# Double-buffered projections: the next block's front emitted ahead of the current block's output tail

### What is the reference?

```python
shift, scale, gate = jnp.split(jax.nn.silu(c) @ ada_w + ada_b, 3, axis=-1)
h = rmsnorm(x, norm_g) * (1.0 + scale[:, None]) + shift[:, None]
proj = jnp.einsum('btd,de->bte', h, w_in)          # D=1024 -> 2056 | 1552 | 2176 columns
o_dn, dn_new = gated_delta_rule(dq, dk, dv, beta, g, dn_st)
o_dn = (rmsnorm(o_dn, dn_norm_g) * jax.nn.silu(z_dn)).reshape(B, T, DN_V)
o_gla, gla_new = gla_chunked(gq, gk, gv, lf, gla_st)
o_gla = (rmsnorm(o_gla, gla_norm_g) * jax.nn.silu(gz)).reshape(B, T, GLA_V)
o_rw, rw_new = rwkv7_scan(r, decay, k, v, kk, a, rw_st)   # then group norm, bonus, silu(rz)
x = x + gate[:, None] * jnp.einsum('bte,ed->btd', jnp.concatenate([o_dn, o_gla, o_rw], -1), w_out)
```

### Which lines change?

`proj` and `hT` get a second buffer each. `mixer_pass` computes the first front ahead of the loop. In each turn it puts the front of the next block (or of the sample block) into a closure, and the tail functions call it as their first statement, so that the next front is emitted between the core and the tail of the current block. `modall` moves from SBUF to DRAM: each of its six column groups is stored by DMA, and `modseg` is loaded from it by (broadcast) DMA where four matmuls and copies made it before.

```diff
+    modall = nc.dram_tensor("modall", [NS + 1, 3 * D], F32).ap()
-    hT = sb("hT", [128, 8, 128], BF16)
-    proj = sb("proj", [128, RW_W], F32)
+    HB = [sb("hT", [128, 8, 128], BF16), sb("hT1", [128, 8, 128], BF16)]
+    PB = [sb("proj", [128, RW_W], F32), sb("proj1", [128, RW_W], F32)]
+    hT = Ref(HB[0])
+    proj = Ref(PB[0])
+    k.pre_tail = None
...
+    def front_into(l, seg, wcols, cache, slot):
+        save = (proj.t, hT.t)
+        proj.t, hT.t = PB[slot], HB[slot]
+        front(l, seg, wcols, cache)
+        proj.t, hT.t = save
+
+    def run_pre_tail():
+        f = k.pre_tail
+        k.pre_tail = None
+        if f is not None:
+            f()
...
-        for seg in psegs:
-            front(l, seg, wcols, cache)
+        front_into(l, psegs[0], wcols, cache, 0)
+        for t, seg in enumerate(psegs):
+            proj.t, hT.t = PB[t % 2], HB[t % 2]
+            nxt = psegs[t + 1] if t + 1 < NT else sbatch
+            k.pre_tail = (lambda nxt=nxt, t=t: front_into(l, nxt, wcols, cache, (t + 1) % 2))
             core(l, seg)
+            run_pre_tail()
             post(seg)
-        front(l, sbatch, wcols, cache)
...
+        proj.t, hT.t = PB[NT % 2], HB[NT % 2]
+        batch_core(l)
...
     def extract_mod(lhsT, n, c0, ncols):
-        for j in range(ncols // 512):
-            b = k.bank()
-            k.mm(b[0:n, :], lhsT, modall[:, c0 + j * 512:c0 + (j + 1) * 512])
-            k.cp(modseg[0:n, j * 512:(j + 1) * 512], b[0:n, :])
+        if lhsT == "prompt":
+            k.dma(modseg[0:n, 0:ncols], bc(modall[NS:NS + 1, c0:c0 + ncols], [n, ncols]))
+        else:
+            k.dma(modseg[0:n, 0:ncols], modall[0:n, c0:c0 + ncols])
...
     def rms_gate_store(seg, nh, hd, gain, gate_in, col0, eps, src=None):
         kind, idx, n, row = seg
+        run_pre_tail()
...
     def rw_out(n, row, src, v_, rz, bsum, pc):
+        run_pre_tail()
```

More of the change, by code:

```diff
@@ L327, in memset, with __init__, __getitem__ @@
         self.e(eng, "memset", ap=ap, constant=val)
+class Ref:
+    def __init__(self, t):
+        self.t = t
+    def __getitem__(self, key):
+        return self.t[key]
 def v3(ap, a):
@@ L386, in build @@
     stage = [sb(f"stage{i}", [128, 1088], F32) for i in range(2)]
-    modall = sb("modall", [NS + 1, 3 * D], F32)
     modseg = sb("modseg", [128, 2 * D], F32)
@@ L411, in build @@
     if USE_R:
-        k.R.update(["CMR", "cq", "proj", "S_dn", "S_gla", "M_rw"] + [f"g{i}" for i in range(26)])
+        k.R.update(["CMR", "cq", "proj", "proj1", "S_dn", "S_gla", "M_rw"] + [f"g{i}" for i in range(26)])
     def cmat(i, r, c):
@@ L490, in seg_mod @@
         if kind == "sb":
-            extract_mod(CM[0:NS + 1, C_ID, 0:NS], NS, c0, ncols)
+            extract_mod("batch", NS, c0, ncols)
     def front(l, seg, wcols, cache=None):
@@ L612, in layer_mod @@
             gb = hT[0:NS + 1, :, :].rearrange("p a b -> p (a b)").bitcast(F32)
+            mo = hb[0:NS + 1, :].bitcast(F32)
             k.dma(gb, bc(ada_b[l:l + 1, cc * 512:(cc + 1) * 512], [NS + 1, 512]))
-            k.tt(modall[:, cc * 512:(cc + 1) * 512], b[0:NS + 1, :], gb, ALU.add)
-        k.dma(x_t[0:NS + 1, :], bc(norm_g[l:l + 1, :], [NS + 1, D]))
-        k.stt(modall[:, D:2 * D], modall[:, D:2 * D], 1.0, x_t[0:NS + 1, :], ALU.add, ALU.mult)
+            k.tt(mo, b[0:NS + 1, :], gb, ALU.add)
+            if cc in (2, 3):
+                k.dma(x_t[0:NS + 1, 0:512], bc(norm_g[l:l + 1, (cc - 2) * 512:(cc - 1) * 512], [NS + 1, 512]))
+                k.stt(mo, mo, 1.0, x_t[0:NS + 1, 0:512], ALU.add, ALU.mult)
+            k.dma(modall[:, cc * 512:(cc + 1) * 512], mo, q="pool")
     def softplus_parts(out, x, n, w, t1, t2):
@@ L631, in dn_phase @@
         k.ts(PC[:, 6280:6284], PC[:, 6280:6284], -1.0, ALU.mult)
-        extract_mod(CM[0:NS + 1, C_SELP, :], 128, 0, 2 * D)
+        extract_mod("prompt", 128, 0, 2 * D)
         k.memset(TL, 0.0)
@@ L647, in post @@
                 k.dma(p_dn[l].rearrange("h k v -> k h v"), S_dn[:], q="pool")
-        mixer_pass(l, DN_W, pre, dn_segment, post, batch_core=dn_batch if BATCH_S else None)
+        mixer_pass(l, DN_W, pre, dn_segment, post, batch_core=dn_batch)
     def dn_segment(l, seg):
@@ L903, in post @@
                 k.dma(p_gla[l].rearrange("(hp h2) k v -> (h2 k) hp v", h2=2), S_gla[:], q="pool")
-        mixer_pass(l, GLA_W, pre, gla_segment, post, batch_core=gla_batch if BATCH_S else None)
+        mixer_pass(l, GLA_W, pre, gla_segment, post, batch_core=gla_batch)
     def gla_segment(l, seg):
@@ L1086, in post @@
                 k.dma(srow, proj[n - 1:n, 0:1664])
-        mixer_pass(l, RW_W, pre, rw_segment, post, batch_core=rw_batch if BATCH_S else None)
+        mixer_pass(l, RW_W, pre, rw_segment, post, batch_core=rw_batch)
     def rw_segment(l, seg):
@@ L1374, in out_phase @@
             bload(PC[:, 0:D], final_norm_g[0:1, :], D)
-        extract_mod(CM[0:NS + 1, C_SELP, :], 128, 2 * D, D)
+        extract_mod("prompt", 128, 2 * D, D)
         for seg in psegs + [sbatch]:
```

### What does the profiler show before the change?

The page is one execution under the profiler, slowest core; times in us unless marked ns, Lnnn a source line. Parts: engine busy times, 40 slices in busy tenths (PEclk is TensorE's granted clock), DMA queues, the critical chain, the costliest instruction groups (busy, mean ns, idle before and its releaser), DMA issues.

```text
span 10636.1 us, 76048 instructions; the slowest of 8 cores (10611.5 to 10636.1 us)
## 1 busy us (share of the span) xinstructions
PE 5703.6 (54%) x22012; PEld 3974.9 (37%) x22012; DVE 4645.5 (44%) x8167; ACT 1921.8 (18%) x3294; POOL 217.3 (2%) x330
## 2 busy tenths in 40 slices
PE   4555554453666666643445555554536666666433
PEld 1333333231455555532113333332325555444311
DVE  1545455343544444442125545443434444444433
ACT  1222222131111111110012222212311111111100
POOL 0000000000000000000000000000000000000000
PEclk6555555666555555555665555555655555555556
DMA  3000000202000000002220000002020000000022
GB/s 103 12 8 12 12 8 13 79 20 75 4 5 5 4 5 4 5 15 76 82 88 11 12 8 12 12 21 71 20 71 5 4 5 4 6 5 4 18 80 65
DMA packets 177668, 285.46 MB, mean 27 GB/s; under 512 B 53801, under 2 KB 103785, under 8 KB 177102
## 3 DMA queue, kind: packets, MB, share of 16 engines
q1 hardware_dynamic: 155790, 211.17, 6.7%
q0 software_dynamic: 21472, 69.42, 1.8%
HBM read 211.32 MB, written 69.40 MB: 26 GB/s over the span
## 4 chain that ended last, share of the span: by engine, by line
PE 44%; DVE 26%; issue 11%; DMA 9%; ACT 8%; DVEq 1%; SPq 0%; POOL 0%; ACTq 0%; POOLq 0%
PE ps L269 44%; DVE g L269 18%; ACT L269 3%; ACT g L269 3%; DVE sm L269 3%; DVE cq L269 2%; DMA stage<-omix 2%; DMA stage<-w_in 1%; DMA stage<-ada_w 1%; DMA s_dn<-g 1%; DVE proj L269 1%; DVEq L162 1%; ACT sm L269 1%; DMA g<-st_rw 1%; ACT proj L269 1%
## 5 line engine op out<-in xcount | busy, mean ns | idle before, releaser
L269 PE MATMUL ps<-g 128*128 128x128 f32 (+3 forms) x9728 | 2362.4, 408 | 861.8 <-DVE g L269 739.7
L269 PEld LDWEIGHTS ps<-g 128*128 128x128 f32 (+2 forms) x9728 | 2149.2, 317 | 1035.9 <-issue 1033.7
L269 ACT CAST g<-ps 128x512 fp32r<-128x512 f32 (+3 forms) x900 | 495.0, 550 | 3555.8 <-PE ps L269 3241.4
L269 PE MATMUL ps<-CM,g 128*128 128x128 f32 (+3 forms) x1746 | 415.5, 401 | 1187.7 <-DVE g L269 1011.4
L269 PE MATMUL ps<-W,hT 128*128 128x512 bf16 (+6 forms) x3808 | 881.4, 398 | 261.5 <-DMA hT<-hts 227.7
L269 ACT ACT_TABLE_LOAD x514 | 659.5, 1283 | 1800.4 <-DVE sm L269 1151.4
L269 DVE CAST g<-ps 128x512 fp32r<-128x512 f32 (+4 forms) x962 | 606.6, 631 | 657.2 <-PE ps L269 651.7
L269 DVE TENSOR_TENSOR g<-g,ps 128x512 fp32r<-128x512 f32 x616 | 423.6, 688 | 896.5 <-PE ps L269 890.5
L269 PEld LDWEIGHTS ps<-CM,g 128*128 128x128 f32 (+3 forms) x1746 | 298.5, 211 | 1262.7 <-issue 1258.7
L269 PE MATMUL ps<-g,CMR 128*128 128x512 f32 (+2 forms) x930 | 496.0, 654 | 318.7 <-DVE g L269 308.0
L269 PEld LDWEIGHTS ps<-W,hT 128*128 128x128 bf16 (+1 forms) x3808 | 374.5, 111 | 775.4 <-issue 530.6
(11 more groups left out here) (146 smaller groups left out, 6347.3 us busy)
## 6 DMA issues: line engine op xcount, KB each, us to landing
stage<-ada_w SPq DMA_DIRECT2D x96, 256.0 KB, 2.7
omix<-g POOLq DMA_DIRECT2D x96, 256.0 KB, 2.3
stage<-w_in SPq DMA_DIRECT2D x32, 544.0 KB, 4.1
stage<-w_in SPq DMA_DIRECT2D x32, 514.0 KB, 4.2
x_t<-xp SPq DMA_DIRECT2D x32, 512.0 KB, 3.7
stage<-st_dn SPq DMA_DIRECT2D x64, 256.0 KB, 3.1
hT<-hts SPq DMA_DIRECT2D x64, 256.0 KB, 2.8
stage<-omix SPq DMA_DIRECT2D x32, 512.0 KB, 5.4
```

The costliest lines, as they stand in the source:

```text
L269: self.S.op(eng, lambda e: getattr(e, method)(**kw), reads, writes, desc)
```

### What were the times without the change?

| what | value |
|---|---|
| time, median of 3 | 10650.78 us (10649.42 to 10664.41) |
| profiled execution: its own time / span of the slowest core | 10638.03 us / 10636.1 us |
| busy: PE, DVE, ACT, POOL | 5703.6, 4645.5, 1921.8, 217.3 us |
| chain that ended last: PE, DVE, issue, DMA, ACT | 44%, 26%, 11%, 9%, 8% |
| granted TensorE clock, mean of the slowest core | 0.567 |
| granted clock, 200 to 1960 us (DeltaNet), 2100 to 2560 us (GLA), 2900 to 4900 us (RWKV) | 0.55, 0.63, 0.55 |
| a GLA block, from the first operation of one tail's norm on VectorE to the next | 2314.23 to 2340.42 us |
| RWKV tail on VectorE (copy of `PSO` to the last multiply) | 3252.42 to 3263.1 us |

### Did it help?

Change in run time: +2.5%.

| | before | after |
|---|---|---|
| time, median (lowest to highest), 8 runs each | 10650.57 us (10643.62 to 10664.41) | 10914.64 us (10903.92 to 10926.36) |
| ratio after / before, 95% interval | | 1.0246 [1.0235, 1.0257] |
| profiled execution: its own time / span of the slowest core | 10638.03 / 10636.1 us | 10911.12 / 10909.6 us |
| busy: PE, DVE, ACT | 5703.6, 4645.5, 1921.8 us | 5581.8, 4602.9, 1841.5 us |
| chain that ended last: PE, DVE, issue, DMA, ACT | 44%, 26%, 11%, 9%, 8% | 43%, 26%, 10%, 11%, 9% |

The kernel became 2.5% slower although every compute engine in the table was busy for less time. The chain's DMA share rose from 9% to 11%, which is the first sign of a store on the path.

What follows compares the result with a forecast made beforehand. The prediction took a serial chain on VectorE to bound the kernel at block boundaries. It summed 10651 + 190 (GLA) + 130 (RWKV) + 40 (DeltaNet) to about 11010 us and forecast 11000 us, range 10840 to 11120 us.

Steps and rivals of the forecast that it cites:

- GLA: GLA boundaries: the tail starts about when it now ends, whole shift paid, about 6 us x 32 = 190 us slower.
- RWKV: RWKV boundaries: tail ends near 3271, where the next core's VectorE work began near 3267; about 4 us x 32 = 130 us.
- DeltaNet: DeltaNet boundaries: 25.2 us only permuted, table load about -1.3 us, store about +3 us; net 0 to 2.6 us, about 40 us.
- The higher granted clock in the projection: DeltaNet boundary, within the faster case: with shorter table loads, it gains 5 us; chance of faster 0.04.
- The second buffers and the modulation by DRAM: Layer's modulation through DRAM: worth some 10 us either way; the second buffers got no term of their own.
- The rival: GLA and RWKV stay level, delayed tail hidden by next core's TensorE work; DeltaNet boundary gains 5 us; 10490 us, faster 0.04.

### Why was the prediction right?

The forecast was 11000 us (10840 to 11120), slower, from a tail that VectorE may start only after the next projection is copied. Measured: 10914.64 us against 10650.57 us.

**The main cause.** The change puts the PSUM copies of the next block's projection ahead of the current block's tail in VectorE's and ScalarE's queues. VectorE then waits for TensorE's projection matmuls and does the tail afterwards, while TensorE waits for the next core's operands (6.03 us at the GLA boundaries read). In GLA and RWKV the old order already ran the tail under these matmuls, so the change took an overlap away; in DeltaNet, where the projection has to wait for the norm on VectorE, there was no such overlap, and the change made none. Two runs bracket this. With the front emitted behind the tail again, and all else of the change kept, the kernel took 10642.04 us beside 10639.67 us of the kernel before. With only the copies moved behind the tail, and the norm and the matmuls left ahead of it, it took 10440.18 us: GLA and RWKV were back at their old periods, and DeltaNet was 6.2 us per block below its own, because the tail now ran under its projection. So the early copies are what costs, and the early norm and matmuls bring a gain in DeltaNet. The Trainium skill, "PSUM — Partial Sum Buffer", section "Engine vs sequencer instructions", says that the queues of ScalarE and VectorE are strictly first in, first out. This case's traces agree: in the changed kernel with tiles of its own for the tail, where no store is waited for, a copy of the next GLA core whose operand was ready at 2333.4 us started at 2338.96 us, behind the tail.

**The part of it that is the store, about half.** The tail writes its result to a tile that DeltaNet's and GLA's cores reuse in their first operations. With the tail directly ahead of the next core, the core waits until the store of that tile is done: 2.41 us at the DeltaNet boundary read, and 35.5 us at twelve GLA boundaries in a row, 4.38 us of them at a single one whose store was issued late. Over the whole trace these stores were waited for 64 times and 170.2 us after the change, and once and 1.2 us before it. With tiles of its own for the tail the changed kernel took 10767.65 us, 1.0119 of the kernel before instead of 1.0246, or some 135 us less. The rest is a balance: by the block periods of that run, GLA was 108 us and RWKV 58 us above the kernel before, and DeltaNet 56 us below it. So DeltaNet's loss in the changed kernel is all the store's, and that of GLA and RWKV is mostly the exposed tail. The store's wait is a consequence of the order as well: with the front behind the tail the store has the whole projection to finish in, and no store of `omix` was waited for in that run's trace.

**Term by term** (32 boundaries each). The three terms were forecast at 360 us together and measured at 257 us by the periods; the sizes of GLA and RWKV were too large by 43 and 66 us, and the forecast range was wide enough to take that:

- GLA, forecast about +6 us each, 190 us. Measured +4.6 us, 147 us. The tail did start about when it ended before, 6 us later. The size was taken from one boundary of the kernel before, where the next core waited 1.22 us for the store; in the whole trace this was the only one that did, and it was the one whose store GpSimd issued 2.1 us after the result instead of 0.6 us. After the change the core waited at all 12 boundaries of one stretch (35.5 us, 3.0 us each). The forecast took the 4.5 us from the tail's result to the next core's operation as the store's delay, the same before and after. But at the boundary ahead of it the kernel before took 4.8 us for this without waiting for a store, with the last copies of the projection and the core's first matmuls. After the change the store alone sets that time, and it is shorter: 3.0 us at one boundary read, 4.6 us at the one with the late issue.
- RWKV, forecast +4 us each, 130 us. Measured +2.0 us, 64 us. The missed step: the next core begins with twelve shift matmuls that need only the projection, and they now run under the tail. The forecast let VectorE begin the core near 3267 us in the kernel before, right behind the first of these matmuls; it began at 3268.61 us. Counted from the start of the projection's matmuls, the core's VectorE work began at 17.6 us before and at 20.8 us after, so 3.2 us later, and two waits of 0.44 us within the core went; the mean over all blocks is 2.0 us. In the kernel before VectorE waited 3.44 us for the first of them, and 0.44 us each for two of the following ones, and the pair of one-row matmuls took 2.07 us, at a granted clock of 0.50 (the lower of TensorE's two levels, 1.2 GHz) from 3265 to 3275 us. In the kernel after, the shift matmuls follow the projection directly, the granted clock was 0.92 from 3373.5 to 3379.5 us, the pair took 1.12 us, and VectorE waits for none of them at the boundary read. The mean of these one-row 512-column matmuls fell from 1109 to 720 ns over the whole program.
- DeltaNet, forecast 0 to 2.6 us each, about 40 us. Measured +1.1 and +1.8 us in the two layers, about 46 us. The parts were as forecast: the order only permutes 25 us; one square root finds its table loaded, so VectorE waits 0.40 us for it where it waited 1.68 us; the store wait came on top. With the tail's own tiles the period was 98.97 us, 1.7 us below before: 1.28 us of it are the table's, the rest was not taken apart. The higher granted clock in the projection, which the forecast had named as a possible gain, did not show: the 40 matmuls took 9.67 us after and 9.33 us before at the boundaries read.
- The second buffers and the modulation by DRAM; the forecast gave the modulation 10 us either way. With the front behind the tail again and both kept, the kernel measured 0.9999 [0.9989, 1.0009] of the kernel before, so nothing for the two together.

The Trainium skill, "ScalarE: Activation LUTs", section "What ACT_TABLE_LOAD costs", puts a switch at about 1283 ns for the load and 1380 ns for a drain. The load agrees with this case (1283 ns on average). The drain does not show here: VectorE's wait fell by 1.28 us when the load went, the load alone. Nor does it show where ScalarE had just been busy: in the kernel before, an activation ended at 999.43 us, the load of another table began at 999.44 us, and the next activation at 1000.74 us. The 64 loads fewer (514 to 450) are two per DeltaNet boundary, one in the tail and one at the next core's first SiLU. The second brought nothing at the boundaries read: from the core's first product to VectorE's copy of `TLS` it took 14.96 us in the kernel before and 14.97 us without the load, in the changed kernel with the tail's own tiles.

**The rival.** The forecast's strongest way to a faster kernel was that the next core's TensorE work hides the delayed tail in GLA and RWKV while DeltaNet gains 5 us per block, with 10490 us. The trace of the changed kernel shows why not: TensorE gets one transpose far in GLA, and twelve matmuls in RWKV, before it needs VectorE, which is in the tail.

What stays open: the last 32 us of the difference in span, at the starts and ends of passes and in the layer's preparation, were not taken apart.

### What carries over to other kernels?

Where engines take their instructions in the order of emission, moving a stage earlier moves its waits as well: move up the part that feeds an idle engine (here the matmuls), and leave the part that waits for it (here the copies from PSUM) behind the work that can fill the wait. Before a "prefetch" of this kind, look in the trace whether TensorE already runs ahead of the tail; in two of three passes here it did, and with the old order the second buffers bought nothing (0.9999). A store that still reads a tile is a hidden part of such a boundary: when the tile's next user comes closer, give the store's result a tile of its own (here 135 us). And read a wait from all its repetitions: the one GLA boundary of the kernel before that the forecast was read from was the only one of 32 with a wait for the store.

### What did the runs show of the hardware that was not expected?

The same short matmuls cost more or less by where they stood: the pair of one-row matmuls took 2.07 us at a granted clock of 0.50, after TensorE had been idle for 5.29 us, and 1.12 us at 0.92, right behind the projection. GpSimd issued a single GLA store late: 2.2 us after the tail's last operation in the kernel after (2365.6 to 2367.8), against 0.6 us at the boundary before it, and 2.1 us in the kernel before (2346.2 to 2348.3). VectorE was idle for most of that time in the kernel after. Each of the two traces has one such store of 102; why was not tried.
